# Token-major routing products, more filler products ahead of the masks, a Sqrt table moved, one h2 part on GpSimd

## What was changed

- The router product takes the tokens as the stationary operand and the 36 columns of weights as the moving one, so logits come out by token. The copy to `lg_T` and the transposes back are gone. Each `route_logits` call issues 8 products of 128x36 where it issued 4 of 36x256.
- Sums, transposes and `h2T` signal each half of the tokens by itself.
- Filler products (`keep_busy`): 5 before the last `turn_sum`, 4 before the last `route_logits`, 26 before the masks (20 before).
- Ranks: two products where there were three, signalled before the two that make the counts. `iota` starts at 1, which removes one subtraction; the maximum of the counts is taken later.
- One of the four parts of `h2` is made on POOL; the first gathers wait for two parts only.
- ACT loads the Sqrt table before the sums of squares of the routing, and in the tail after the overflow branch instead of before it.

```diff
-            sp.wait_ge(route_pe, 8)
+            sp.wait_ge(logits_in, 4)
...
+            def keep_busy(n):
+                for _ in range(n):
+                    mm(bank(5)[:, 0:P], ones, before, start=True, stop=True)
             def turn_sum(k):
-                pe.wait_ge(out_dve, 2 * (k + 1))
-                pe.wait_ge(turned_read, k) if k else pe.wait_ge(m_split_l, 8)
-                for c in range(4):
-                    for t in range(TT):
+                pe.wait_ge(turned_read, 2 * k) if k else pe.wait_ge(m_split_l, 8)
+                for t in range(TT):
+                    pe.wait_ge(out_dve, 2 * k + t + 1)
+                    for c in range(4):
...
             def route_logits(k):
-                pe.wait_ge(turned_read, k + 1)
                 pe.wait_ge(route_in, 32)
-                for c in range(4 * k, 4 * k + 4):
-                    g = 64 * (c % 2)
-                    last = mm(bank(2)[g:g + NR, 0:T], w_route[:, c, :], h2T[:, c, :], start=(c < 2), stop=(c >= KC - 2))
+                for t in range(TT):
+                    pe.wait_ge(turned_read, 2 * k + t + 1)
+                    for c in range(4 * k, 4 * k + 4):
+                        last = mm(bank(2 + t)[:, 0:NR], h2T[:, c, t * P:(t + 1) * P], w_route[:, c, :],
+                                  start=(c == 0), stop=(c == KC - 1))
...
+            keep_busy(5)
             turn_sum(3)
+            keep_busy(4)
             route_logits(3)
-            pe.wait_ge(route_dve, LG_COPIED)
-            for t in range(TT):
-                last = mm(bank(3)[:, NR * t:NR * t + NR], lg_T[:, t * P:(t + 1) * P], twice[:, 0:NR], start=True, stop=True)
-            keep_busy(20)
+            keep_busy(26)
             pe.wait_ge(route_dve, MASK_READY)
-            mm(bank(1)[:, 0:NE], before, m_mask[:, 0, :], start=True, stop=True)
-            mm(bank(1)[:, NE:2 * NE], before, m_mask[:, 1, :], start=True, stop=False)
-            mm(bank(1)[:, NE:2 * NE], ones, m_mask[:, 0, :], start=False, stop=True)
-            mm(bank(1)[:, 2 * NE:3 * NE], ones, m_mask[:, 0, :], start=True, stop=False)
-            mm(bank(1)[:, 2 * NE:3 * NE], ones, m_mask[:, 1, :], start=False, stop=True).then_inc(route_pe, 1)
+            mm(bank(3)[:, 0:2 * NE], before, m_mask.rearrange("p t n -> p (t n)"), start=True, stop=False, skip_group_check=True)
+            mm(bank(3)[:, NE:2 * NE], ones, m_mask[:, 0, :], start=False, stop=True, skip_group_check=True).then_inc(ranks_in, 1)
+            mm(bank(6)[:, 0:NE], ones, m_mask[:, 0, :], start=True, stop=False)
+            mm(bank(6)[:, 0:NE], ones, m_mask[:, 1, :], start=False, stop=True).then_inc(counts_in, 1)
...
+            act_(nlam, one_c, ACT.Sqrt)
             rline = Line(act, route_act)
...
-            for t in range(TT):
-                for u in range(2):
-                    rline(act_(h2[:, t, 8 * u:8 * u + 8, :], ..., ACT.Copy, scale=rstd[:, t:t + 1]))
+            for t, u in ((0, 0), (1, 0), (0, 1)):
+                rline(act_(h2[:, t, 8 * u:8 * u + 8, :], ..., ACT.Copy, scale=rstd[:, t:t + 1]))
...
             act_over = act.value_load(over_i[0:1, 0:1], min_val=0, max_val=1)
-            act_(nlam, one_c, ACT.Sqrt)
...
             with act.If(act_over > 0):
...
+            act_(nlam, one_c, ACT.Sqrt)
...
+            pool.wait_ge(route_dve, 2)
+            pool.wait_ge(out_dve, 8)
+            pool.wait_ge(chunk_used, CHUNKS)
+            nc.gpsimd.tensor_scalar(h2[:, 1, 8:16, :], ..., rstd[:, 1:2], None, ALU.mult).then_inc(last_h2, 1)
...
-            dve.wait_ge(route_pe, 8)
-            for g in (0, 64):
-                rline(V.tensor_copy(lg_T[g:g + NR, :], bank(2)[g:g + NR, 0:T]))
-            dve.wait_ge(route_pe, 9)
+            dve.wait_ge(logits_in, 4)
             for t in range(TT):
-                rline(stt_(logits[:, t], bank(3)[:, NR * t:NR * t + NR], rstd[:, t:t + 1], bias_r, ALU.mult, ALU.add))
+                rline(stt_(logits[:, t], bank(2 + t)[:, 0:NR], rstd[:, t:t + 1], bias_r, ALU.mult, ALU.add))
...
-            rline(ts_(rank0, rank0, 1.0, None, ALU.subtract))
-            rline(V.tensor_reduce(over_f, bank(1)[:, 2 * NE:3 * NE], AX.X, ALU.max))
             def finish_routing():
+                dve.wait_ge(counts_in, 1)
+                rline(V.tensor_reduce(over_f, bank(6)[:, 0:NE], AX.X, ALU.max))
```

More of the change, by code:

```diff
@@ L90 @@
 SMALL_ALL = 16 * 10
-ROUTE_ACT = 15
-LG_COPIED, GROUP_MAX, TOP_TWO, MASK_READY, RANK_READ, ROUTE_FLAG = 5, 13, 29, 32, 35, 53
+ROUTE_ACT = 14
+GROUP_MAX, TOP_TWO, MASK_READY, RANK_READ, ROUTE_FLAG = 10, 26, 29, 30, 49
 LAST_PAIRS = [(0, 0, (7, 3)), (1, 0, (0, 1)), (0, 1, (2, 4)), (1, 1, (5, 6))]
@@ L283, in constants @@
     c[:, C_ONES:C_ONES + 128] = 1.0
-    c[:, C_IOTA:C_IOTA + 64] = np.arange(64)[None, :]
+    c[:, C_IOTA:C_IOTA + 64] = 1.0 + np.arange(64)[None, :]
     c[:, C_TWICE:C_TWICE + 64] = (i % 64)[:, None] == np.arange(64)[None, :]
@@ L414, in encoder @@
         rows_high, rows_low = (at(o, 2, 512, tensor=late) for o in (L_HIGH, L_LOW))
-        sq_junk, lg_T = at(LATE, 512), at(LATE + 512, T)
+        sq_junk = at(LATE, 512)
         gu_part = at(LATE + 1024, 512)
@@ L448, in encoder @@
         route_in, turned_read = sem("route_in"), sem("turned_read")
-        route_pe, route_dve, route_act = sem("route_pe"), sem("route_dve"), sem("route_act")
+        route_dve, route_act = sem("route_dve"), sem("route_act")
+        last_h2 = sem("last_h2")
+        sum_turned, logits_in, ranks_in, counts_in = sem("sum_turned"), sem("logits_in"), sem("ranks_in"), sem("counts_in")
         full = [sem(f"expert_piece_in{i}") for i in range(NSLOT)]
@@ L933, in _ @@
                             turn_merged((c - 3) // 2)
+            def keep_busy(n):
+                for _ in range(n):
+                    mm(bank(5)[:, 0:P], ones, before, start=True, stop=True)
             def turn_sum(k):
-                pe.wait_ge(out_dve, 2 * (k + 1))
-                pe.wait_ge(turned_read, k) if k else pe.wait_ge(m_split_l, 8)
-                for c in range(4):
-                    for t in range(TT):
-                        last = turn(bank(c // 2)[:, (c % 2) * T + t * P:(c % 2) * T + t * P + P],
+                pe.wait_ge(turned_read, 2 * k) if k else pe.wait_ge(m_split_l, 8)
+                for t in range(TT):
+                    pe.wait_ge(out_dve, 2 * k + t + 1)
+                    for c in range(4):
+                        last = turn(bank(t)[:, c * P:c * P + P],
                                     x_sb[:, t, NB * k + c * P:NB * k + c * P + P], ident)
-                last.then_inc(route_pe, 1)
+                    last.then_inc(sum_turned, 1)
             def route_logits(k):
-                pe.wait_ge(turned_read, k + 1)
                 pe.wait_ge(route_in, 32)
-                for c in range(4 * k, 4 * k + 4):
-                    g = 64 * (c % 2)
-                    last = mm(bank(2)[g:g + NR, 0:T], w_route[:, c, :], h2T[:, c, :], start=(c < 2), stop=(c >= KC - 2))
-                last.then_inc(route_pe, 1)
+                for t in range(TT):
[3 more added lines that the diff above has]
+                                  start=(c == 0), stop=(c == KC - 1))
+                last.then_inc(logits_in, 1)
             for k in range(4):
@@ L970, in _ @@
                         route_logits(k - 1)
+            keep_busy(5)
             turn_sum(3)
+            keep_busy(4)
             route_logits(3)
-            def keep_busy(n):
-                for _ in range(n):
-                    mm(bank(5)[:, 0:P], ones, before, start=True, stop=True)
-            pe.wait_ge(route_dve, LG_COPIED)
-            for t in range(TT):
-                last = mm(bank(3)[:, NR * t:NR * t + NR], lg_T[:, t * P:(t + 1) * P], twice[:, 0:NR], start=True, stop=True)
-            last.then_inc(route_pe, 1)
-            keep_busy(20)
-            pe.wait_ge(route_dve, MASK_READY)
-            mm(bank(1)[:, 0:NE], before, m_mask[:, 0, :], start=True, stop=True)
-            mm(bank(1)[:, NE:2 * NE], before, m_mask[:, 1, :], start=True, stop=False)
-            mm(bank(1)[:, NE:2 * NE], ones, m_mask[:, 0, :], start=False, stop=True)
-            mm(bank(1)[:, 2 * NE:3 * NE], ones, m_mask[:, 0, :], start=True, stop=False)
-            mm(bank(1)[:, 2 * NE:3 * NE], ones, m_mask[:, 1, :], start=False, stop=True).then_inc(route_pe, 1)
+            keep_busy(26)
+            pe.wait_ge(route_dve, MASK_READY)
+            mm(bank(3)[:, 0:2 * NE], before, m_mask.rearrange("p t n -> p (t n)"), start=True, stop=False, skip_group_check=True)
+            mm(bank(3)[:, NE:2 * NE], ones, m_mask[:, 0, :], start=False, stop=True, skip_group_check=True).then_inc(ranks_in, 1)
+            mm(bank(6)[:, 0:NE], ones, m_mask[:, 0, :], start=True, stop=False)
+            mm(bank(6)[:, 0:NE], ones, m_mask[:, 1, :], start=False, stop=True).then_inc(counts_in, 1)
             keep_busy(3)
@@ L1006, in gather @@
                 if n == 0:
-                    pe.wait_ge(route_act, ROUTE_ACT - 2)
```

(46 more changed lines are left out.)

## The computation

```python
x = x + token_mixers(h, ...)             # ends in merged @ w_out
t = rms_norm(x, g_ffn)
g_logits = t @ w_group + b_group         # 4 groups
g_idx = argmax(g_logits)
e_logits = (t @ w_router + b_router)     # 4 groups x 8 experts
e_sel = e_logits of group g_idx
top_v, top_i = top_k(softmax(e_sel), 2)
weights = top_v / sum(top_v) * softmax(g_logits)[g_idx]
y = sum over the 32 experts of combine * ((silu(t @ w_gate) * (t @ w_up)) @ w_down)
x = rms_norm(x + y, g_final)
```

## Baseline

| what | us |
|---|---|
| time, median of 3 runs (1884.59 to 1889.84) | 1889.42 |
| the profiled execution's own time | 1888.64 |
| its span | 1886.8 |
| PE busy | 1807.2 |
| DVE busy | 897.8 |
| ACT busy | 542.5 |
| POOL busy | 82.2 |
| mean granted PE clock, share of full | 0.988 |

### Its profile

How to read it: one execution, slowest core, us unless ns; L and a number is a source line. 1 busy time by engine, 2 the same in 40 slices (tenths; PEclk the granted TensorE clock), 3 DMA queues, 4 the chain that set the end, 5 groups by cost and what they waited for, 6 DMA issues and landing times. The chain is left out here.

```text
span 1886.8 us, 28891 instructions
## 1 busy us (share of the span) xinstructions
PE 1807.2 (96%) x12231; PEld 1162.0 (62%) x12231; DVE 897.8 (48%) x1491; ACT 542.5 (29%) x894; POOL 82.2 (4%) x56
## 2 busy tenths in 40 slices
PE   7999999999999999999899999999999999999995
PEld 7978999987787778888743444433444434444342
DVE  6865557655646776675423333323323333333233
ACT  5643333443445666444410000001000100000003
POOL 0011020020200000110000000000000000000001
PEclk9999999999999999999999999999999999999998
DMA  6533423423333447757599999999999999999995
GB/s 239 182 132 113 135 91 128 142 93 133 113 113 124 144 156 251 289 201 264 204 382 421 421 421 421 421 421 421 421 421 420 421 421 421 421 421 421 422 420 238
DMA packets 127997, 539.80 MB, mean 286 GB/s; under 512 B 15601, under 2 KB 15867, under 8 KB 78075
## 3 DMA queue, kind: packets, MB, share of 16 engines
q1 hardware_dynamic: 127595, 537.92, 72.6%
q10 hardware_dynamic: 272, 0.01, 0.0%
HBM read 535.80 MB, written 2.10 MB: 285 GB/s over the span
## 5 line engine op out<-in xcount | busy, mean ns | idle before, releaser
L659 PE MATMUL banks<-rounded 128*128 128x256 f32 (+1 forms) x1280 | 448.0, 350 | 4.6 <-DVE rounded L1494 4.6
L1494 DVE TENSOR_TENSOR rounded<-arena,rounded 128x512 fp32r<-128x512 f32 x480 | 336.9, 725 | 205.2 <-ACT rounded L1177 202.4
L661 PE MATMUL banks<-rounded 128*128 128x256 f32 (+1 forms) x1280 | 434.2, 339 | 0.0
L660 PE MATMUL banks<-rounded 128*128 128x256 f32 (+1 forms) x1280 | 434.1, 339 | 0.0
L1177 ACT ACTIVATE rounded<-arena 128x512 fp32r<-128x512 f32 x480 | 295.4, 630 | 377.9 <-PE banks L661 374.9
L1026 PE MATMUL banks<-arena 128*64 128x512 f32 x1400 | 367.3, 597 | 4.1 <-DMA arena<-in_w_exp_up_dram 3.5
L1897 DVE SCALAR_TENSOR_TENSOR arena<-banks,arena 128x512 f32<-128x512 f32 x248 | 186.1, 750 | 220.0 <-PE banks L1067 206.7
L659 PEld LDWEIGHTS banks<-rounded 128*128 128x128 f32 x1280 | 246.0, 192 | 39.8 <-issue 6.6
L661 PEld LDWEIGHTS banks<-rounded 128*128 128x128 f32 x1280 | 245.7, 192 | 26.3
L660 PEld LDWEIGHTS banks<-rounded 128*128 128x128 f32 x1280 | 246.2, 192 | 22.9
L1026 PEld LDWEIGHTS banks<-arena 128*64 128x64 f32 x1400 | 108.5, 137 | 184.1 <-issue 182.5
(11 more groups left out here) (269 smaller groups left out, 1193.4 us busy)
## 6 DMA issues: line engine op xcount, KB each, us to landing
arena<-in_w_exp_down_dram SPq DMA_DIRECT2D x89, 1024.0 KB, 26.3
arena<-in_w_in_dram SPq DMA_DIRECT2D x88, 1024.0 KB, 4.9
arena<-in_w_exp_up_dram SPq DMA_DIRECT2D x88, 1024.0 KB, 24.5
arena<-in_w_exp_gate_dram SPq DMA_DIRECT2D x87, 1024.0 KB, 25.7
upper<-in_w_exp_gate_dram SPq DMA_DIRECT2D x41, 1024.0 KB, 26.0
upper<-in_w_exp_up_dram SPq DMA_DIRECT2D x40, 1024.0 KB, 25.7
upper<-in_w_exp_down_dram SPq DMA_DIRECT2D x39, 1024.0 KB, 26.3
arena<-in_w_out_dram SPq DMA_DIRECT2D x16, 1024.0 KB, 5.4
```

The lines of the kernel that those rows point to most:

```text
L659: mm(out, lh, rh, start=first, stop=False, skip_group_check=True)
L660: mm(out, lh, rl, start=False, stop=False, skip_group_check=True)
L661: return mm(out, ll, rh, start=False, stop=final, skip_group_check=True)
L1494: tt_(low, unit(m // 4)[:, m % 4, :], high.bitcast(F32), ALU.subtract).then_inc(split_l, 1)
```

## Forecast, written ahead of the run

The expert loop was taken as bound by the load rate, 421 GB/s, so an earlier first gather moves the end equally. Routing 4.8, less blocks 2.2, plus tail 1.3: 3.9 us less, predicted 1885.3 us, range 1880.8 to 1889.3.

## Measured

New time over old: 0.9968, so close to no change.

| | before | after |
|---|---|---|
| time, median, us | 1888.64 (1884.29 to 1890.21) | 1880.95 (1878.32 to 1884.28) |
| ratio, 95% interval | | 0.9968 (0.9959 to 0.9978) |
| profiled execution, its span, us | 1888.64, 1886.8 | 1881.48, 1879.6 |
| mean granted PE clock | 0.988 | 0.993 |

The kernel became faster by 0.32%, about 6.0 us by the ratio (4.2 to 7.7). Medians differ by 7.7 us, since the runs of either kernel spread over some 6 us.

A forecast was written before the change was run, and what follows sets the result against it.

The forecast's parts named there:

- the routing between the last sum of x and the first gather of the experts: Last sum to first gather: shorter chain, full PE clock, fewer rank and DVE operations together win 4.8 us.
- what moves the first reload moves the end: Expert loop at load rate, 421 GB/s; first reload waits for first expert products, so an earlier gather brings the end equally forward.
- PE kept busy would hold full clock: Fillers before the masks: 52 instructions take about 6 us and end with the masks; before, 0.18 us each.
- Sum to logits: Last sum to logits: about 5.0 us instead of 7.85, 2.9 us won by dropping copy, second transposes and Sqrt load.
- Masks to gather: Masks to first gather, 3.84 us before: 0.9 us of late fillers, 0.6 of rank instructions, 0.4 of DVE operations saved.
- The DVE chain from the logits to the masks: DVE work from logits to masks, 926.84 to 932.66 before, keeps its length.
- The price of the router's products inside the product with w_out: Three router products inside the w_out product, 16 instructions in some 1.8 us instead of 8 in 1.06: plus 2.2 us.
- The tail: Kernel's end: loses the 1.28 us Sqrt load, hidden while ACT waits for the last sums; 1.3 us less.
- a gain within 0.3%: Whole kernel: a time within 0.3% of before, chance 0.58; faster by more 0.36, slower by more 0.06.

## Review

### Why the prediction came out as it did

The main cause of the measured gain is the routing between the last sum of x and the first gather of the experts: 17.51 us before, 12.51 us after, 5.0 us less in the profiles. It was foretold at 4.8 us. With 46 filler products more in that place the gather came 9.8 us later and the stretch from it to the last down products stayed at 923.7 us, as in the kernels before and after, which shows that each microsecond there goes to the end. In all eight profiles (before, changed, and six variants) 916.1 to 916.5 us pass from the first reload of a weight slot to the last down products, so what moves the first reload moves the end, as the prediction reasoned.

The parts of these 5.0 us:

- *Clock, 1.3 us*, 0.4 in the first of the steps below and 0.9 in the second. The forecast was that PE kept busy would hold full clock, and it did. Before, the granted clock fell to half after PE had been busy for 2.15 of 5 us; 40 filler instructions took 7.29 us and ended 0.9 us after the masks. With more fillers and nothing else changed, the kernel before had full clock and its gather came 1.3 us nearer to the last sum. With all fillers ahead of the masks taken out of the changed kernel, the clock fell, the first reload came 1.8 us later, and the ratio to before went from 0.9968 to 0.9988, 3.8 us, twice what its profile shows. In the routing of the three kernels that keep the idle time of before or have no fillers the clock fell in each profile; in the five others it didn't. The worth of 1.3 us is read from one profile of each kernel; the times don't confirm it, as the kernel before with more fillers took 1.0007 (0.9997 to 1.0016) of the time of before. That activity releases the throttle of PE's clock is also what the Trainium skill states in "TensorE: Matmul & The Clock Gate", Part 1; the granted clock of these stretches, 0.51 before and 1.00 after, agrees.
- *Sum to logits, besides the clock, 2.7 us.* The whole step was foretold at 2.9 us and measured at 3.15 (7.85 to 4.70). 1.1 us of it belongs to logits that come out by token: with copies and transposes put back it took 5.78 us. The other 1.6 us (7.42 us in the kernel before with fillers, to 5.78) weren't tested apart, but the lines part them: 0.8 us are the Sqrt table loaded early (the copy of the logits began 0.93 us after the router product with the load in the chain and 0.11 us without), and 0.8 us the work by halves of the tokens (4.81 to 3.99 us from the sum to the end of that product).
- *Masks to gather, besides the clock, 1.1 us.* The whole step was foretold at 1.9 us and measured at 1.97 (3.84 to 1.87): 0.9 us of late fillers, the clock's, 0.6 us of fewer rank instructions and 0.45 us of two small DVE operations, these two read from the lines (2.31 to 0.79 us from the masks to the ranks, less the 0.9; 1.53 to 1.08 us from the ranks to the gather).
- The DVE chain from the logits to the masks was foretold unchanged and grew by 0.1 us (5.82 to 5.94).

The price of the router's products inside the product with w_out was foretold as 2.2 us and was 1.8: the blocks are 0.6 us further apart, three times. In each call the 16 short product instructions delayed the next product of the block by 1.70 us, where 1.8 had been reckoned (16 at 0.12 us would be 1.92), and the 8 long ones by 1.08 us. Against it the token-major product wins only 1.1 us up to the logits (1.0 us at the gather). With it alone undone, the kernel took 1882.88 us, ratio 0.9971 beside 0.9968, which the spread of the runs doesn't tell apart: the part of the change that stood first in its description pays for itself at best, and by the profiles it loses 0.8 us.

The tail was foretold as 1.3 us and was 1.29. The kernel before with this part alone shows 16.29 us from the last down products to the final scaling (17.59 before) and took 0.11% less (0 to 0.23%). The Trainium skill gives 1283 ns for a table load in "ScalarE: Activation LUTs", What ACT_TABLE_LOAD costs, and the traces agree with 1.28 us. It adds a drain of 1380 ns to each switch; by that the tail would have won 2.7 us, and the measured 1.29 us decide against it here.

Where the prediction was off is the size of its sum: 3.9 us foretold, 5.4 us by the two profiles from the first block's sum on, 6.0 us by the ratio. The mis-sized terms are the block price (0.4 too high) and the routing (0.2 too low). One term was missing: from the issue of the first store to the end, 6.95 us instead of 7.82. All five profiles of kernels with the new routing have 6.9 to 7.0 us, all three with the old one 7.8, whichever tail they had. In the old ones a last trickle of 16 to 33 GB/s goes on until 7.0 us behind the issue of the first store, in the new ones it is missing; why was not found. So a gain within 0.3% was called likeliest, and it came out as 0.32%, with an interval (0.22 to 0.41%) that reaches to both sides of that bound. The median of 1880.95 us stands at the lower edge of the range from 1880.8 us. Of its 4.4 us below the forecast of 1885.3 us, 0.8 us are the starting point: the forecast counted from 1889.42 us, the median of three runs, and that of twelve is 1888.64 us.

The rest between the two profiles, 1.8 us, lies ahead of the blocks. There the eight kernels run almost the same instructions, and yet the first block's sum started anywhere from 843.87 to 849.77 us. It goes with the clock: what the granted clock of the 21 stretches of 40 us up to 840 us lacks to full adds up to 0.13 of one stretch in the earliest profile, 0.16 and 0.21 in the next two (845.50, 846.75), and 0.30 or 0.31 in the five latest (848.57 and on). The runs' times go the same way: of the changed kernel's twelve the three of 1878.3 to 1878.5 us have a mean granted clock of 0.994 or 0.995, the five of 1882.9 to 1884.3 us 0.990 or 0.991. It is spread, not an effect of the change that could be shown. It may be why the fillers' 1.3 us didn't show in the time of the kernel before, and the 2.7 us between the changed kernel and the one without nine of its fillers can't be put down to them: the two profiles agree to 0.01 us from the last sum to the gather.

### What to carry to other kernels

Where a serial stretch stands between two long pipelines, its length goes to the end in full; count it from one event to another that both kernels have, not from the start of the span. Filler products are worth it when they end with the wait: with none the clock fell and the first reload came 1.8 us later, nine placed ahead of two short waits held back the logits by 0.3 us, and 46 too many cost 9.8 us. A product turned to save a transpose has to be paid at each place where it is issued (here 1.8 us inside the blocks for 1.1 us behind them), so price the calls inside the busy loop before the one on the serial path, and load a table where its engine waits anyway.

### What the runs showed of the hardware

- The place where the clock falls isn't fixed. With the same instructions in the routing it covered the fillers in one profile (7.29 us for 40 instructions at 0.18 us), and in another the last router product (1.93 instead of 1.06 us), part of the fillers (6.03 us) and, in a second fall, most of the first gather (5.47 instead of 3.84 us).
- A float32 product of 128x128 with 36 columns takes 0.23 us at full clock (two instructions for each product, 16 in 1.87 us), about as much as one with 128 columns (0.24 us, 32 in 3.84 us): the short side saves next to nothing. Four products with 36 stationary columns and 256 moving ones, written in turn to two halves of the partitions, took 1.06 us.
- One part of h2, 128x1024, took 3.86 us on POOL and 2.18 us on ACT; beside it the DVE chain of the masks took 5.8 to 6.3 us in the profiles, 5.8 us without it; where it was longer, one operation of 0.17 us had taken 0.27 to 0.60 us. Whether POOL's work is the reason isn't shown, as in one profile with it the chain took 5.8 us too.
